# A hybrid streaming encoder: x loaded feature-major beside its rows, instead of transposed on TensorE

## The chip, the cores and the metric

The kernel runs on the 8 cores of one Trainium2 chip. The metric is the time of the slowest core in microseconds (us); an execution is compared by its device time. Each core has its engines: TensorE (PE; its weight loads are shown apart as PEld), VectorE (DVE), ScalarE (ACT), GpSimd (POOL) and SyncE (SP), which issues most DMAs. The engines run their own instruction streams in order and meet at semaphores.

## The reference

One layer, for one prompt of 4096 frames and 8 short streams of 16 frames:

```
xn   = rms_norm(h, ln_g)                       # over 1024 features, fp32
proj = xn @ w_in                               # 1024 -> q/k/v of group A, a, b, z_A, q/k/v/z of group B
A:  conv4 + silu, l2-normed q/k, decay g = -exp(a_log) * softplus(a + dt_bias), beta = sigmoid(b),
    gated delta rule in blocks of 64 frames, per-head rms norm, * silu(z_A)
B:  softmax attention over the own chunk of 64 and the 8 before, per-head norms and bias, * silu(z_B)
h = h + concat(A, B) @ w_out
h = h + sigmoid(h @ w_ple_gate) * rms_norm(p @ w_ple_proj, ple_norm_g)
```

Where the text speaks of a token's factor, it is `rsqrt(mean(x*x) + 1e-6)` of `rms_norm`: one number for each frame. The weights carry `ln_g`.

## The kernel before, in words

Each core owns 512 frames, and computes the state before them itself: its input is the prompt up to its own last frame, at the end of 4096 rows, with zeros ahead. The kernel has phases that end with a barrier of all engines. The first, `project_a`, is the one that changes. It takes the rows in 32 tiles of 128 frames and a last tile of 16 (the stream's frames), two tiles to a **block** of 256 columns, 16 blocks. For each block it computes `w_in.T @ x.T` for 8 groups of 128 output channels (12 in the last two blocks), the gates a and b, the convolution, SiLU and the products of keys with keys.

Products run in fp32r with operands split in a high part and a remainder: three products (`matmul3`, L76 to L78) for each of 8 feature slices, so 24 matmuls of 260 columns make one **group**. For this x must stand feature-major (`a_xT_hi`, `a_xT_lo`: 128 features on partitions, 8 slices, frames in columns).

A tile of x goes this way before the change: SP or ACT loads 128 rows (`a_x`, two buffers); ACT squares them with a sum for each row (`square`, L572); GpSimd makes the factor from the sum (`norm`, L510, L512); ACT multiplies the rows by it (`scale`, L577); PE transposes eight 128x128 squares into PSUM (`transposes`, L719, `a_psT`, one buffer for all tiles, so a tile's transposes wait until VectorE has taken the one before: `lo_ok`); ACT copies the high part out of it (`split_hi`, L587) and starts the next load of the buffer (L590); VectorE subtracts the remainder (`split_lo`, L802).

The order of everything is written out by hand. A block has eight **positions** (`POS = 8`, with one group at each while there are 8 groups), all engines walk the same list of blocks and positions, and at each position an engine does the group's part and then what tables (`x_steps`, `gate_steps`, `kk_at`, `solve_steps`) have put there. In `x_steps` a position of 8 or more is one of the next block. For each group ACT copies the newest tap from PSUM (L686), VectorE adds three taps (L811), ACT does SiLU two groups later (L601); PE may be four groups ahead (four `a_psG`).

Every two blocks give one **solve** of a triangular system, six in this phase. Its 30 steps on VectorE, two instructions each (`recurrence`, L823 a product and L826 a sum, both of SBUF tiles), lie from position 4 of one block to position 2 of the next, up to three between a group's convolutions and the others behind them; then come L874 and L878, and stores of the results (L415, L416). The text calls this block and a half the **heavy** stretch, the rest of the pair the **light** one. A new block's first product waits for the remainders of both its tiles, and the second of them is made by VectorE at position 5 of the block before.

## Time and profile before

| | us |
|---|---|
| median of 3 runs | 1547.64 (1546.36 to 1614.40) |
| the profiled execution | 1561.52 |
| its span on the slowest core, core 0 | 1559.7 |
| spans of the cores | 1533.0 to 1559.7 |
| mean granted clock of TensorE, cores 0 to 3 / 4 to 7 | 0.876 to 0.882 / 0.893 to 0.894 |

The profile is of one execution. Over the whole span PE is busy 86%, DVE 52%, ACT 43% and POOL 22%; the first 633 us are `project_a`. Busy times of PE are modelled, as its matmuls overlap: what a piece of its work costs is best read from the start of one to the start of the next. A granted clock of 1.00 is 2.4 GHz, 0.50 is 1.2 GHz.

### The profile page before, as it was taken

How to read it: one execution, taken by the hardware profiler on the slowest of the kernel's cores; microseconds unless marked ns; L12 is line 12 of the kernel's file. 1: busy time of each engine (PE TensorE's matmuls, PEld its weight loads, DVE VectorE, ACT ScalarE, POOL GpSimd, SP SyncE). 2: the span in 40 equal slices, each digit the busy share in tenths (PEclk: the TensorE clock that was granted, in tenths of full speed). 3: DMA queues.
4: the chain of work that ended last, by engine and by line, in shares of the span. 5: the costliest groups of instructions: out<-in, count | busy, mean ns of one | idle time of the engine just before them, and what ended most of it. 6: DMA issues, size and time to landing. Idle time of an engine off the chain costs nothing. (4 is left out here: it accounts for less than half of the span.)

```text
span 1559.7 us, 32426 instructions; the slowest of 8 cores (1533.0 to 1559.7 us)
## 1 busy us (share of the span) xinstructions
PE 1346.9 (86%) x13097; PEld 1131.0 (73%) x13097; DVE 816.6 (52%) x1754; ACT 672.5 (43%) x1227; POOL 338.1 (22%) x495
## 2 busy tenths in 40 slices
PE   4899898889898999458999799997888579979997
PEld 3899888878898899335776577765677336657886
DVE  4445969695969694134765357432343314644222
ACT  5768676757575754223222233322333123533111
POOL 5313121212121211103344321111335210000000
PEclk9999999998989999658999899999876658987887
DMA  7233342554666654681646877788470521352200
GB/s 184 77 99 86 94 86 82 86 79 89 90 132 119 157 78 97 159 225 46 182 130 173 163 205 203 196 158 236 122 170 29 193 54 43 94 183 84 61 27 16
DMA packets 260459, 186.69 MB, mean 120 GB/s; under 512 B 189733, under 2 KB 221605, under 8 KB 255958
## 3 DMA queue, kind: packets, MB, share of 16 engines
q1 hardware_dynamic: 247270, 159.11, 41.9%
q10 hardware_dynamic: 13040, 25.50, 6.9%
q8 instruction: 104, 1.70, 0.5%
q14 instruction: 45, 0.37, 0.1%
HBM read 132.51 MB, written 54.21 MB: 120 GB/s over the span
## 5 line engine op out<-in xcount | busy, mean ns | idle before, releaser
L76 PE MATMUL a_psG<-a_xT_hi,a_w_hi 128*128 128x260 f32 (+1 forms) x1088 | 329.4, 303 | 9.7 <-DVE a_xT_lo L802 6.6
L78 PE MATMUL a_psG<-a_xT_hi,a_w_lo 128*128 128x260 f32 (+1 forms) x1088 | 318.9, 293 | 0.0
L77 PE MATMUL a_psG<-a_xT_lo,a_w_hi 128*128 128x260 f32 (+1 forms) x1088 | 318.3, 293 | 0.0
L811 DVE SCALAR_TENSOR_TENSOR a_act<-a_psG,a_taps,a_act 128x256 f32<-128x256 f32 x408 | 195.5, 481 | 149.2 <-ACT a_act L686 142.5
L76 PEld LDWEIGHTS a_psG<-a_xT_hi,a_w_hi 128*128 128x128 f32 x1088 | 216.5, 199 | 17.3 <-DVE a_xT_lo L802 7.0
L77 PEld LDWEIGHTS a_psG<-a_xT_lo,a_w_hi 128*128 128x128 f32 x1088 | 217.1, 200 | 0.0
L78 PEld LDWEIGHTS a_psG<-a_xT_hi,a_w_lo 128*128 128x128 f32 x1088 | 216.3, 199 | 0.2 <-issue 0.2
L1474 ACT ACTIVATE d_vn<-d_psC 64x256 f32<-64x256 f32 x128 | 48.1, 377 | 312.4 <-PE d_psC L1680 300.9
L1713 PE MATMUL d_psX<-b_w_hi,b_xT_hi 128*128 128x512 f32 (+1 forms) x264 | 111.7, 423 | 7.8 <-DMA b_xT_lo<-xT 5.0
L1713 PE MATMUL d_psX<-b_w_lo,b_xT_hi 128*128 128x512 f32 (+1 forms) x264 | 112.4, 426 | 0.0
L1713 PE MATMUL d_psX<-b_w_hi,b_xT_lo 128*128 128x512 f32 (+1 forms) x264 | 111.6, 423 | 0.0
L1351 POOL TENSOR_TENSOR d_sgt<-d_S,d_gt 128x128 f32<-128x128 f32 x128 | 49.0, 403 | 244.4 <-DVE d_S L1796 244.0
L686 ACT ACTIVATE a_act<-a_psG,a_taps 128x256 f32<-128x256 f32 x136 | 62.9, 462 | 79.6 <-PE a_psG L78 79.5
L1680 PEld LDWEIGHTS d_psC<-d_r,d_UT 64*64 64x64 f32 x1024 | 70.8, 145 | 30.7 <-issue 19.5
L1656 PE MATMUL d_psC<-d_S,d_Kd 64*64 64x64 f32 x1024 | 49.7, 244 | 45.5 <-DVE d_S L1796 45.5
L1796 DVE TENSOR_TENSOR d_S<-d_sgt,d_psC 128x128 f32<-128x128 f32 x128 | 33.2, 286 | 106.0 <-PE d_psC L1689 80.0
L1656 PEld LDWEIGHTS d_psC<-d_S,d_Kd 64*64 64x64 f32 x1024 | 40.3, 151 | 66.6 <-DVE d_S L1796 53.3
L1680 PE MATMUL d_psC<-d_r,d_UT 64*64 64x64 f32 x1024 | 79.4, 232 | 8.2 <-DVE d_r L1786 8.1
L823 DVE TENSOR_TENSOR a_term<-a_U,a_near 128x30 f32<-128x30 f32 (+9 forms) x180 | 84.4, 469 | 3.3
L719 PE MATMUL a_psT<-a_ident,a_x 128*128 128x128 f32 (+1 forms) x264 | 39.7, 300 | 51.1 <-DVE a_xT_lo L802 36.8
L1786 DVE TENSOR_TENSOR d_r<-d_vt,d_psC 64x256 f32<-64x256 f32 x128 | 49.1, 416 | 58.5 <-PE d_psC L1656 53.7
L719 PEld LDWEIGHTS a_psT<-a_ident,a_x 128*128 128x128 f32 (+1 forms) x264 | 32.8, 156 | 54.8 <-issue 49.9
(381 smaller groups left out, 2738.9 us busy)
## 6 DMA issues: line engine op xcount, KB each, us to landing
d_conv_T<-qkvB SPq DMA_DIRECT2D x16, 1024.0 KB, 6.8
a_x<-in_x_prompt ACTq DMA_DIRECT2D x28, 512.0 KB, 3.7
qkvB<-a_act SPq DMA_DIRECT2D x14, 1024.0 KB, 4.2
b_xT_hi<-xT SPq DMA_DIRECT2D x24, 512.0 KB, 5.2
b_xT_lo<-xT SPq DMA_DIRECT2D x24, 512.0 KB, 6.5
b_stage<-in_w_in ACTq DMA_DIRECT2D x40, 256.0 KB, 5.1
d_krow<-krow SPq DMA_DIRECT2D x32, 256.0 KB, 7.1
rows_b<-b_rows SPq DMA_DIRECT2D x28, 256.0 KB, 5.1
```

The source lines that it names most:

```text
L76: nc.tensor.matmul(out, x_hi, w_hi, start=first, stop=False)
L77: nc.tensor.matmul(out, x_hi, w_lo, start=False, stop=False)
L78: return nc.tensor.matmul(out, x_lo, w_hi, start=False, stop=last)
L686: e.activation(act[b % 2][:, g, :], product_place(n, XN)[:, EDGE:], ACT.Copy, scale=taps[:, HALO, g:g + 1]).then_inc(newest, 1)
L719: last = nc.tensor.transpose(psT[:, k * n:(k + 1) * n], x_raw[t % 2][0:n, k * P:(k + 1) * P], ident[0:n, 0:n])
L811: v.scalar_tensor_tensor(out, product_place(n, XN)[:, first:first + N], taps[:, tap, g:g + 1], out, ALU.mult, ALU.add).then_inc(conv, 1)
L823: v.tensor_tensor(t, U[:, 0:j, j:j + 1].to_broadcast([P, j, length]), nears[n][:, j + 1:, j].unsqueeze(1).to_broadcast([P, j, length]), AL ...
L1351: g.tensor_tensor(sgt[:, two, :], S[n % 2][:, two, :], gt[:, n, two].unsqueeze(2).to_broadcast([P, 2, C]), ALU.mult)\
L1656: last = nc.tensor.matmul(psS[x][c, e, p - 2 * x, :], Kd[t % 2][rows_e, p, c], S[n % 2][rows_e, p, :], start=True, stop=True)
L1680: last = nc.tensor.matmul(psV[x][c, to], UT[t // 2 % UBUFS][c, t % 2, e * PAIRS + p, :], r[c, at], start=True, stop=True)
L1713: last = nc.tensor.matmul(psX[0:m, u % BANKS, :], x, w, start=at % PRODUCTS == 0, stop=at % PRODUCTS == PRODUCTS - 1)
L1786: v.tensor_tensor(heads(r[c, at]), heads(vt[t % 2][c, at]), psS[x][c], ALU.subtract).then_inc(v_r, 1)
```

## The change

The host hands x over a second time, feature-major for each tile (`in_xT_prompt`, 128 features by 8 slices by 128 frames; a change of layout only). ACT, PE, GpSimd and the load queues change their parts:

- A tile's rows are loaded into a buffer of their own (`x_rows`), by ACT, and serve only for the sum of squares. The feature-major tile goes into `x_raw`, also by ACT. The first four loads stay with SP.
- `norm` on GpSimd gets a third instruction: the identity times the factor of each partition, `diag` (128x128).
- PE multiplies a matrix of ones by `diag` (`spread_rstd`): each row of the result is the list of the 128 factors (`psN`). ACT copies it to SBUF (`take_rstd`).
- GpSimd multiplies `x_raw` (128x1024) by it (`scale`), in place.
- `split_hi` and `split_lo` read `x_raw` in SBUF instead of `a_psT`; the next load of `x_raw` waits for `lo_ok`.
- The tables put the parts at other positions, and the parts of the factor stand earlier than the loads of the feature-major tiles.

```diff
@@ the tables of project_a
-            even = (("square", 3), ("scale", 4), ("transposes", 7), ("hi", POS), ("lo", POS + 1), ("spill", POS + 3))
-            odd = (("square", 6), ("scale", POS), ("transposes", POS + 3), ("hi", POS + 4), ("lo", POS + 5), ("spill", POS + 7))
+            even = (("rows", 0), ("square", 1), ("norm", 1), ("spread", 4), ("take", 4), ("load", 3), ("scale", 6), ("hi", POS), ("lo", POS + 1),
+                    ("spill", POS + 3))
+            odd = (("rows", 2), ("square", 5), ("norm", 5), ("spread", POS), ("take", POS), ("load", 6), ("scale", POS + 2), ("hi", POS + 4),
+                   ("lo", POS + 5), ("spill", POS + 7))
...
@@ sync
+            for t in range(2):
+                sp.dma_start(first_rows[t], d.x_p[t * P:(t + 1) * P, :]).then_inc(rows_in[t], 16)
             load_x(0)
...
@@ gpsimd
                 pool.tensor_tensor(rstd[0:n, a:a + 1], var[0:n, a:a + 1], neg_half[0:n, a:a + 1], ALU.pow).then_inc(rstd_ok, 1)
+                pool.wait_ge(rstd_ok, t + 1)
+                if t:
+                    pool.wait_ge(spread, t)
+                pool.tensor_scalar(diag[0:n, 0:n], ident[0:n, 0:n], rstd[0:n, a:a + 1], None, ALU.mult).then_inc(diag_ok, 1)
+
+            def scale(t):
+                n = rows_of(t)
+                x = x_raw[t % 2][:, :, 0:n]
+                pool.wait_ge(x_in[t % 2], 16 * (t // 2 + 1))
+                pool.wait_ge(taken, t + 1)
+                pool.tensor_tensor(x, x, all_rstd[t % 2][:, 0:n].unsqueeze(1).to_broadcast([P, KT, n]), ALU.mult).then_inc(scaled, 1)
...
@@ scalar
+            def load_rows(t):
+                e.wait_ge(ssq_ok, t)
+                e.dma_start(x_rows[0:rows_of(t), :], d.x_p[t * P:(t + 1) * P, :] if t != SAMPLE else d.x_s).then_inc(rows_in[t % 2], 16)
+
+            def load(t):
+                e.wait_ge(lo_ok, t - 1)
+                e.dma_start(x_raw[t % 2][:, :, 0:rows_of(t)], d.xT_p[t] if t != SAMPLE else d.xT_s).then_inc(x_in[t % 2], 16)
+
...
-            def scale(t):
-                n = rows_of(t)
-                e.wait_ge(rstd_ok, t + 1)
-                e.activation(x_raw[t % 2][0:n, :], x_raw[t % 2][0:n, :], ACT.Copy, scale=rstd[0:n, t % 2:t % 2 + 1]).then_inc(scaled, 1)
+            def take_rstd(t):
+                e.wait_ge(spread, t + 1)
+                if t >= 2:
+                    e.wait_ge(scaled, t - 1)
+                e.activation(all_rstd[t % 2][:, 0:rows_of(t)], psN[:, 0:rows_of(t)], ACT.Copy).then_inc(taken, 1)
...
-                e.activation(hi, psT[:, 0:KT * n].rearrange("p (k n) -> p k n", k=KT), ACT.Copy).then_inc(hi_ok, 1)
+                e.activation(hi, x_raw[t % 2][:, :, 0:n], ACT.Copy).then_inc(hi_ok, 1)
...
@@ tensor
-            def transposes(t):
-                pe.wait_ge(scaled, t + 1)
+            def spread_rstd(t):
+                n = rows_of(t)
+                pe.wait_ge(diag_ok, t + 1)
                 if t:
-                    pe.wait_ge(lo_ok, t)
-                n = rows_of(t)
-                for k in range(KT):
-                    last = nc.tensor.transpose(psT[:, k * n:(k + 1) * n], x_raw[t % 2][0:n, k * P:(k + 1) * P], ident[0:n, 0:n])
-                last.then_inc(xT_ps, 1)
+                    pe.wait_ge(taken, t)
+                nc.tensor.matmul(psN[:, 0:n], all_ones[0:n, :], diag[0:n, 0:n], start=True, stop=True).then_inc(spread, 1)
...
@@ vector
-                v.tensor_tensor(lo, psT[:, 0:KT * n].rearrange("p (k n) -> p k n", k=KT), hi.bitcast(F32), ALU.subtract).then_inc(lo_ok, 1)
+                v.tensor_tensor(lo, x_raw[t % 2][:, :, 0:n], hi.bitcast(F32), ALU.subtract).then_inc(lo_ok, 1)
```

Two places show how the instructions move. The first is PE's order where block 4 ends and block 5 begins: the last products of position 7, and the first of the next block (`a_psK` are the products of keys with keys). Before:

```order
L78 MATMUL a_psG<-a_xT_hi,a_w_lo 128x260
L719 MATMUL a_psT<-a_ident,a_x 128x128 [waits a_lo_ok,a_scaled]
L719 MATMUL a_psT<-a_ident,a_x 128x128 x7
L750 MATMUL a_psK<-a_act 64x64 [waits a_kk_ok,a_silu]
L750 MATMUL a_psK<-a_act 64x64 x7
L76 MATMUL a_psG<-a_xT_hi,a_w_hi 128x260 [waits a_conv,a_edges,a_lo_ok]
```

And with the change:

```order
L78 MATMUL a_psG<-a_xT_hi,a_w_lo 128x260
L787 MATMUL a_psK<-a_act 64x64 [waits a_kk_ok,a_silu]
L787 MATMUL a_psK<-a_act 64x64 x7
L76 MATMUL a_psG<-a_xT_hi,a_w_hi 128x260 [waits a_conv,a_edges,a_lo_ok]
```

The eight transposes and their wait for the remainder (`a_lo_ok`) are gone there; the next block's first product has that wait in both.

The second is GpSimd's order over one block whose solve has no part on GpSimd. Before:

```order
L504 COPY a_xT_hi<-a_xT_hi 128x8x4 [waits a_grp_ok,a_lo_ok]
L504 COPY a_xT_lo<-a_xT_lo 128x8x4 [waits a_edges]
L518 TENSOR_SCALAR a_nx<-a_xa 16x256 [waits a_ab_s,a_edges]
L510 TENSOR_SCALAR a_var<-a_ssq 128x1 [waits a_ssq_ok]
L512 TENSOR_TENSOR a_rstd<-a_var,a_neg_half 128x1 [waits a_var_ok]
L521 TENSOR_SCALAR a_na<-a_u 16x256 [waits a_ab_s]
L523 TENSOR_SCALAR a_softplus<-a_na 16x256 [waits a_ab_g]
L525 TENSOR_TENSOR a_u<-a_softplus,a_u 16x256 [waits a_ab_g]
L529 TENSOR_TENSOR a_softplus<-a_ln_w,a_u 16x256 [waits a_ab_s,a_ab_g]
```

And with the change:

```order
L533 TENSOR_TENSOR a_x<-a_x,a_all_rstd 128x1024 [waits a_taken,a_x_in1]
L514 COPY a_xT_hi<-a_xT_hi 128x8x4 [waits a_grp_ok,a_lo_ok]
L514 COPY a_xT_lo<-a_xT_lo 128x8x4 [waits a_edges]
L539 TENSOR_SCALAR a_nx<-a_xa 16x256 [waits a_ab_s,a_edges]
L542 TENSOR_SCALAR a_na<-a_u 16x256 [waits a_ab_s]
L544 TENSOR_SCALAR a_softplus<-a_na 16x256 [waits a_ab_g]
L546 TENSOR_TENSOR a_u<-a_softplus,a_u 16x256 [waits a_ab_g]
L520 TENSOR_SCALAR a_var<-a_ssq 128x1 [waits a_ssq_ok]
L522 TENSOR_TENSOR a_rstd<-a_var,a_neg_half 128x1 [waits a_var_ok]
L526 TENSOR_SCALAR a_diag<-a_ident,a_rstd 128x128 [waits a_spread,a_rstd_ok]
L550 TENSOR_TENSOR a_softplus<-a_ln_w,a_u 16x256 [waits a_ab_s,a_ab_g]
L533 TENSOR_TENSOR a_x<-a_x,a_all_rstd 128x1024 [waits a_taken,a_x_in0]
```

The two scales (L533) stand at positions 2 and 6, the one at 2 ahead of the copies of the block's edge and of the gates.

## Rows read from the trace of the kernel before

**Rows 1.** Windows: PE, PEld, DVE, ACT, POOL busy us (instructions), granted clock, DMA share, GB/s
```profile
155.40:199.80 44.40, 37.22 (x318) 34.93 (x316) 42.19 (x97) 27.97 (x48) 7.92 (x13) 0.91 0.35 91
199.80:231.00 31.20, 31.09 (x277) 29.79 (x278) 16.20 (x36) 22.51 (x39) 8.95 (x12) 0.91 0.38 80
0.00:633.00 633.00, 561.82 (x4936) 534.40 (x4936) 436.73 (x951) 413.74 (x719) 151.23 (x214) 0.94 0.48 101
84.00:146.00 62.00, 62.00 (x599) 59.75 (x598) 32.14 (x67) 46.20 (x80) 15.07 (x24) 1.00 0.33 93
```

**Rows 2.** Waits of the first 640 us, the transposes': us in total, times, longest
```profile
PE a_psT L719 <- DVE a_xT_lo L802: 36.8, 17, 4.0
PE a_psT L719 <- ACT a_x L577: 14.3, 3, 10.0
```

**Rows 3.** Timeline of PE at transposes that wait for nothing: start us, us
```profile
114.68 1.04 PE L719 MATMUL a_psT<-a_ident,a_x 128*128 128x128 f32 x8
...
115.47 0.37 PE L76 MATMUL a_psG<-a_xT_hi,a_w_hi 128*128 128x260 f32 x1
```

**Rows 4.** Timelines of DVE and PE from block 4 to block 5 [idle before]
```profile
198.55 1.22 DVE L802 TENSOR_TENSOR a_xT_lo<-a_psT,a_xT_hi 128x1024 fp32r<-128x1024 f32 x1
...
199.91 1.94 PE L719 MATMUL a_psT<-a_ident,a_x 128*128 128x128 f32 x8 [3.05 <-DVE a_xT_lo L802]
201.78 1.12 PE L750 MATMUL a_psK<-a_act 64*64 64x64 f32 x16
...
202.83 0.58 PE L76 MATMUL a_psG<-a_xT_hi,a_w_hi 128*128 128x260 f32 x1
...
207.07 0.28 PE L76 MATMUL a_psAB<-a_xT_hi,a_w_ab_hi 128*32 128x256 f32 x1
```

**Rows 5.** The page's group of the convolutions, and timelines where DVE and POOL both run
```profile
L811 DVE SCALAR_TENSOR_TENSOR a_act<-a_psG,a_taps,a_act 128x256 f32<-128x256 f32 x408 | 195.5, 481 | 149.2 <-ACT a_act L686 142.5
...
151.35 1.23 DVE L870 TENSOR_TENSOR a_near<-a_near,a_betal 128x1024 f32<-128x1024 f32 x1
151.48 1.15 POOL L510 TENSOR_SCALAR a_var<-a_ssq 128x1 f32<-128x1 f32 x1 [3.94 <-ACT a_squares L572]
...
157.37 0.31 DVE L823 TENSOR_TENSOR a_term<-a_U,a_near 128x84 f32<-128x84 f32 x1
...
186.87 0.19 POOL L510 TENSOR_SCALAR a_var<-a_ssq 128x1 f32<-128x1 f32 x1 [3.72 <-ACT a_squares L572]
...
188.97 0.36 DVE L823 TENSOR_TENSOR a_term<-a_U,a_near 128x108 f32<-128x108 f32 x1
...
189.06 0.99 POOL L523 TENSOR_SCALAR a_softplus<-a_na 16x256 f32<-16x256 f32 x1
190.13 0.72 POOL L525 TENSOR_TENSOR a_u<-a_softplus,a_u 16x256 f32<-16x256 f32 x1
...
190.23 0.73 DVE L823 TENSOR_TENSOR a_term<-a_U,a_near 128x84 f32<-128x84 f32 x1
```

**Rows 6.** Single lines of POOL: count, ns min/median/max, first and last start
```profile
L495 POOL TENSOR_TENSOR a_w_lo<-a_act,a_w_hi x8: 1261/1284/1495, 15.4 to 51.3; 128x512 fp32r<-128x512 f32 x8
L536 POOL TENSOR_TENSOR a_decay<-a_args x6: 1916/1917/1922, 134.8 to 510.7; 128x1024 f32<-128x1024 f32 x6
```

**Rows 7.** Timeline of PE in the start and at tile 4
```profile
25.30 0.42 PE L76 MATMUL a_psG<-a_xT_hi,a_w_hi 128*128 128x260 f32 x1
25.52 0.42 PE L77 MATMUL a_psG<-a_xT_lo,a_w_hi 128*128 128x260 f32 x1
...
62.47 1.97 PE L719 MATMUL a_psT<-a_ident,a_x 128*128 128x128 f32 x8 [3.90 <-ACT a_x L577]
64.37 1.12 PE L750 MATMUL a_psK<-a_act 64*64 64x64 f32 x16
```

**Rows 8.** The loads of x and the solves' stores, with times to landing
```profile
L590 ACTq DMA_DIRECT2D a_x<-in_x_prompt x28: 334/334/372, 46.3 to 530.8; - x28
...
DMA to landing us min/median/max: 2.0/3.8/16.9
...
L416 SPq DMA_DIRECT2D rows<-a_near x6: 3079/7612/10787, 197.7 to 574.7; - x6
...
DMA to landing us min/median/max: 11.8/15.0/18.6
```

More of the change, by code:

```diff
@@ L215, in project_a @@
         scaled = ph.sem("a_scaled")
-        xT_ps = ph.sem("a_xT_ps")
+        rows_in = [ph.sem(f"a_rows_in{i}") for i in range(2)]
+        diag_ok, spread, taken = ph.sem("a_diag_ok"), ph.sem("a_spread"), ph.sem("a_taken")
         hi_ok = ph.sem("a_hi_ok")
@@ L272, in put @@
                 x_steps[b, x].append((kind, t))
-        for t, steps in ((2, (("square", 0), ("scale", 1), ("transposes", 2), ("hi", 3), ("lo", 4))),
-                         (3, (("square", 2), ("scale", 3), ("transposes", 5), ("hi", 5), ("lo", 6)))):
+        for t, steps in ((2, (("square", 0), ("norm", 0), ("spread", 1), ("take", 1), ("scale", 2), ("hi", 3), ("lo", 4))),
+                         (3, (("rows", 1), ("square", 2), ("norm", 2), ("spread", 3), ("take", 3), ("scale", 4), ("hi", 5), ("lo", 6)))):
             for kind, x in steps:
@@ L548, in step @@
                     for kind, t in x_steps[b, x]:
-                        if kind == "square":
+                        if kind == "norm":
                             norm(t)
+                        elif kind == "scale":
+                            scale(t)
                         elif kind == "edge":
@@ L559, in _ @@
             norm(1)
+            scale(0)
+            scale(1)
             for m in range(HALVES):
@@ L695, in step @@
                     for kind, t in x_steps[b, x]:
-                        if kind == "square":
+                        if kind == "load":
+                            load(t)
+                        elif kind == "rows":
+                            load_rows(t)
+                        elif kind == "square":
                             square(t)
-                        elif kind == "scale":
-                            scale(t)
+                        elif kind == "take":
+                            take_rstd(t)
                         elif kind == "hi":
@@ L770, in step @@
                     for kind, t in x_steps[b, x]:
-                        if kind == "transposes":
-                            transposes(t)
+                        if kind == "spread":
+                            spread_rstd(t)
                     if ("product", b) in gate_steps[b, x]:
```

57 lines of the change are left out of this document (33 added, 24 removed).

## The prediction

> **What bounds the kernel now.** I read the page first, then the windows, then what TensorE and VectorE wait for, then both engines instant by instant around one boundary between blocks. The change touches the first phase alone, project_a, which fills the first 633 us of 1559.7. In it the windows [rows 1] show two kinds of stretch. From 84 to 146 us TensorE is busy all the time: it is the bound, and VectorE is half idle. From 155.4 to 199.8 us VectorE is busy 42.2 of 44.4 us and TensorE only 37.2: there VectorE is the bound, because it works off the triangular recurrence of a pair of blocks beside its convolutions. From 199.8 to 231 us TensorE is the bound again (31.1 of 31.2). There are six such pairs of blocks, one for each solve, 75 us apart; the six stores of the solves show the count and, from 197.7 to 574.7 us, the distance [rows 8]. A change in TensorE's work pays in full in the first kind of stretch and not in the second, and one on VectorE the other way round.
>
> The transposes that go away cost most where they are waited for: TensorE stood idle 36.8 us before them for VectorE (17 times) and 14.3 us for ScalarE's scaling (3 times) [rows 2]. One might book all of it as gain. The boundary at 199.8 us shows why not [rows 4]. VectorE's remainder of tile 11 runs from 198.55 to 199.77 us; TensorE waits 3.05 us for it, does eight transposes (1.87 us until 201.78), the key products (1.05 us), and then starts the next block at 202.83. But the first product of that block waits for the same remainder itself. Take the transposes away and the wait passes to the product: what is saved is only what stood between them.
>
> **The change part by part**, against the profiled execution's own 1561.5 us (13.9 us above the median of 1547.6).
>
> *a. Transposes out, spread in, where nobody waits.* Eight transposes cost 0.79 us of TensorE (114.68 to 115.47) [rows 3]. A spread is one f32 product of 128 columns. Lower bound: one transpose, 0.1 us; upper: as long as the 16 records of key products at the low clock, 1.05 us [rows 4]. A real f32 product should cost two to four of the transposes' 0.1 us: 0.3 us. Of 33 tiles 17 + 3 were waited for [rows 2], so 13 remain, at 0.5 us: -6.5 us.
>
> *b. The boundary after each heavy pair.* From the end of the remainder (199.77) to the end of the first group (207.07) 7.3 us pass [rows 4]. Afterwards the key products stand before the wait, and only the group is left. It starts after an idle time, and at the low clock two products start 0.22 us apart (25.30 and 25.52) [rows 7], so 24 of them take up to 5.2 us; before, the group took 4.24 because transposes and keys had used up part of the slow time. I take 5.0: -2.3 us, six times. Bounds: -2.1 (all of the group slow) and -3.1 (as long as before).
>
> *c. GpSimd scales: what that does to VectorE.* GpSimd gets a 128x1024 tensor_tensor for each tile. Nearest rows: 128x512 takes 1.28 us, and 128x1024 with two broadcast inputs 1.92 [rows 6]; here only one input is broadcast, so I take twice the first less one start (0.19, as the one-column op has it), 2.4 us. GpSimd is busy 151 of 633 us [rows 1] and has the time. But VectorE doesn't run free beside it: a product of 84 elements took 0.31 us alone and 0.73 us beside a GpSimd tensor_tensor that ran from 190.13 to 190.85, and ended just after it; GpSimd's one-element op took 1.15 us instead of 0.19, until VectorE's 1024-element op ended [rows 5]. Beside a GpSimd tensor_scalar, a VectorE op was hardly longer (0.36 us for 108 elements, where 84 take 0.31 alone). So tensor_tensor blocks while it runs. Of the three scales in a heavy stretch (positions 6, 2, 6), two fall among the recurrence's ops, which read SBUF twice; between them stand single convolutions, which read PSUM and are free (L811, 481 ns [rows 5]; I count 0.3 us as cover). The third comes when VectorE is at convolutions and the remainder, about level with it. Two by 2.1 us is 4.2; the diagonals (three tensor_scalars) and the third scale 0.4; 0.6 of the 2.2 us that VectorE isn't busy [rows 1] absorb some. I take +4.0 us per pair. Lower bound 0, if the scales find VectorE at convolutions; upper: three scales and three diagonals of 0.5 us in full, 8.7. A gain is excluded, as VectorE loses no work: the remainder now reads SBUF, and a 128x1024 op on SBUF takes 1.23 us [rows 5], as long as the remainder from PSUM [rows 4].
> The Trainium skill (SBUF — State Buffer, Who interferes with whom) states that a VectorE instruction with two SBUF inputs and a GpSimd instruction that reads SBUF exclude each other for the whole instruction, whoever starts first. By that rule diagonals count like scales and a pair pays nearer 8.7 us than 4.0, which speaks against the change; the tensor_scalar row above doesn't bear out that half of it.
>
> *d. The start.* Four loads instead of two stand ahead of the weights, SP issues two more, the factor and the scaling now pass GpSimd, TensorE, ScalarE and GpSimd again, and two scales (4.8 us) stand on GpSimd ahead of its first weight remainder, which has a stage to free. Nothing hides these wholly, since the first block takes weights as they come; the most is the two scales and two issues of 0.33 us [rows 8], 5.5 us, the least 0: +3. Against it stands tile 4, for whose scaling TensorE waited 3.90 us at 62.47; its transposes then took 1.90 us [rows 7]. At most both go, and the slow clock after them: I take -5 (bounds 0 and -7), since keys and SiLU still stand there. Together -2.
>
> *e. Without a price here.* ScalarE loses 33 scalings and gets 33 takes of an eighth of the elements and 33 more load issues of 0.33 us on its queue [rows 8]: less work, but no gain, as neither stretch has it as its bound (28.0 us busy of 44.4, 22.5 of 31.2 [rows 1]). Its new waits for the remainder (load at positions 3 and 6) come behind its waits for VectorE's convolutions of nearly the same positions, so the copies queued behind them are held little. 16.8 MB more are read; mean transfer share is 0.48 [rows 1]. The rows of an even tile are now loaded one position before its square. Between lie, in a light block, the gate product, one set of keys and a group, 64 matmul records; 599 took 62 us [rows 1], so some 6.6 us, against a median landing of 3.8 us but a worst of 16.9, when the solve's stores (landing after 15.0 us) are under way [rows 8]. If ScalarE stands there, four PSUM buffers (96 matmuls, 10 us) cover it.
>
> **Sum:** a -6.5, b 6 x -2.3 = -13.8, c 6 x +4.0 = +24, d -2: +1.7 us, or 1563 in the profiled terms and **1549 us** as a median.
>
> **The rivals.**
> 1. *The scales cost little* (GpSimd gets between, or its op is shorter). For it: in the light blocks VectorE has half its time free. Then c is 0 to +1 per pair: -22 to -16 us, about 1529; with b at -3.1 and d at -5, -30, and the edge of 2%. Chance 0.25, of which 0.08 are beyond 2%.
> 2. *The shared access becomes the bound* (the other side). In 155.4 to 199.8 us VectorE has 2.2 us of slack, and what blocks it moves the remainder of tile 11 and with it the block. With 8.7 us per pair: 52 - 22 = +30, about 1577; from 8.9 us per pair it is slower by over 2%. By the skill's rule named above this would be the likely end. Against it: the tensor_scalar row. Chance 0.22, of which 0.13 beyond 2%.
> 3. *The rows come late*: ScalarE stands at the square after each heavy block, diagonal, spread, scale and split follow. With a landing of 16.9 us it is 10.3 us late; 10 are covered, so mostly nothing, and six times 2 us if not: 1561. Chance 0.08, 0.01 beyond.
> 4. *All the waits go*: the transposes (33 x 0.79 = 26 us) and 51 us of waits: 1471. The boundary at 199.8 speaks against it, since the product waits for the same. Chance 0.03.
>
> **How the numbers follow.** The forecast (1535 to 1565) has 0.42. A measurement of this kernel tells about 2%, 31 us, from no change. Faster by over 2%: 0.08 + 0.03 = 0.11, and 0.01 for a start better than I think: 0.12. Slower: 0.13 + 0.01 = 0.14. Within: 0.74. The range leaves 0.1 on each side: down to 1522 (rival 1 with part of its best), up to 1578 (rival 2 near full).
>
> **What would show it.** Windows around the new 155 to 200 us: VectorE busy still over 90%, the stretch about 4 us longer, its recurrence ops with single ones of 1 to 2.5 us beside GpSimd's scale. PE: no wait for the remainder in mid-block, the first product of a block waiting for it, no transposes. POOL: 32 scales of about 2.4 us, longer beside VectorE. Block 1 should start before 65 us. Wrong it would be if scales run over 3.5 us or hold the gate chain behind them on GpSimd, if a spread costs over 1 us, or if ScalarE waits for rows for more than 5 us in all.

## The result, and the profile after it

The changed kernel takes 1590.1 us (median of 4 runs, 1589.23 to 1626.04) against 1554.7 for the kernel before on the same chip: 1.0226 times as long, 95% interval 1.0155 to 1.0297. The profiled executions are 1589.2 and 1561.5 us. The forecast was 1549 us, within 2%, in a range up to 1578. It was slower, and outside the range.

Ratios leave out the executions in a slower state of the chip, such as those of 1626.04 and, before, 1614.40 us. Totals of single runs scatter here by more than the effects in question. So the phases are compared in the traces, by the first record of TensorE's gate product (a_psAB) of a block, as the median of the eight cores, in us:

```
                          gates 0  gates 1  gates 3  gates 15  six pairs  next phase
before                      37.7     74.9    136.4     591.2     455.5      650.8
changed                     49.4     86.7    145.7     624.8     479.0      683.8
difference                 +11.8    +11.8     +9.3     +33.6     +23.5      +33.0
```

"Six pairs" is the way from the gates of block 3 to those of block 15, and "next phase" its first product. What follows takes 891.5 us, 896.8 before. So the loss is 33 us in the first phase: 11.8 in the start, where -2 was forecast, and 23.5 in the six pairs, where about +4 to +10 was (c less b, and part of a). Between the gates of blocks 1 and 3 the change gained 2.5.

The windows of the changed kernel's slowest core, with the columns of [rows 1]:

```profile
0.00:666.00 666.00, 542.58 (x4738) 518.35 (x4738) 479.52 (x953) 387.16 (x720) 258.49 (x281) 0.92 0.53 122
162.00:206.00 44.00, 36.50 (x305) 34.76 (x303) 39.88 (x80) 22.77 (x42) 16.73 (x18) 0.88 0.34 92
84.00:146.00 62.00, 62.00 (x597) 59.76 (x596) 39.51 (x65) 40.35 (x79) 27.38 (x34) 1.00 0.48 134
```

TensorE has 19 us less to do in its phase than in [rows 1] and yet stands idle 123 us of 666 (71 of 633 before). VectorE has two instructions more and is busy 43 us more: its instructions have become longer. Between 84 and 146 us TensorE is still never idle.

The costs that the forecast put on single instructions, from single lines of the changed kernel (count, ns min/median/max, first and last start):

```profile
L533 POOL TENSOR_TENSOR a_x<-a_x,a_all_rstd x33: 463/2377/2795, 14.4 to 601.9; 128x1024 f32<-128x1024 f32 x32, 128x128 f32<-128x128 f32 x1
L757 PE MATMUL a_psN<-a_diag,a_all_ones x66: 257/275/582, 12.7 to 593.0; 128*128 128x128 f32 x64, 16*128 16x16 f32 x2
L839 DVE TENSOR_TENSOR a_xT_lo<-a_x,a_xT_hi x33: 272/1218/2718, 18.3 to 617.0; 128x1024 fp32r<-128x1024 f32 x32, 128x128 fp32r<-128x128 f32 x1
```

The scale takes 2.38 us (forecast 2.4), and the remainder is as long from SBUF as it was from PSUM. A spread has two records, which overlap each other and the next product.

And TensorE's and ScalarE's waits in the first 680 us:

```profile
ACT a_act L633 <- DVE a_act L848: 96.2, 44, 6.0
...
PE a_psG L76 <- DVE a_act L848: 36.0, 17, 3.5
...
PE a_psN L757 <- POOL a_diag L526: 32.8, 3, 12.7
PE a_psK L787 <- ACT a_act L633: 31.8, 6, 7.5
```

These take the place of the 51 us of [rows 2]. The first is the SiLU's wait for convolutions. The second is new in size (3.7 us before, on core 5): a product waits for its PSUM buffer, which VectorE's convolutions still hold. The third lies in the start. The fourth is the key products' wait for the keys' SiLU (L633), once per pair. It was 7.0 us in all before, on core 5, 1.2 at most. ScalarE itself waited for rows at its squares:

```profile
ACT a_x_rows L606 <- DMA a_x_rows<-in_x_prompt: 12.2, 5, 5.1
```

The prediction had named more than 5 us of this as a sign of being wrong.

### The profile page after: what moved, and what is told of

Its sections match the earlier page's. It is cut to its first block and busy times, and to the rows that moved or that the text cites. A ratio compares the mean times of both kernels' runs of the same rounds, so it can differ in the third digit from the quotient of the medians.

```text
span 1587.4 us, 32226 instructions; the slowest of 8 cores (1568.6 to 1587.4 us)
## 1 busy us (share of the span) xinstructions
PE 1319.8 (83%) x12899; PEld 1105.0 (70%) x12899; DVE 858.0 (54%) x1754; ACT 645.2 (41%) x1227; POOL 445.4 (28%) x562
## 5 line engine op out<-in xcount | busy, mean ns | idle before, releaser
L76 PE MATMUL a_psG<-a_xT_hi,a_w_hi 128*128 128x260 f32 (+1 forms) x1088 | 333.9, 307 | 55.0 <-DVE a_act L848 36.0
L77 PE MATMUL a_psG<-a_xT_lo,a_w_hi 128*128 128x260 f32 (+1 forms) x1088 | 322.6, 297 | 0.0
L78 PE MATMUL a_psG<-a_xT_hi,a_w_lo 128*128 128x260 f32 (+1 forms) x1088 | 322.5, 296 | 0.0
L76 PEld LDWEIGHTS a_psG<-a_xT_hi,a_w_hi 128*128 128x128 f32 x1088 | 220.6, 203 | 64.1 <-DVE a_act L848 39.9
L77 PEld LDWEIGHTS a_psG<-a_xT_lo,a_w_hi 128*128 128x128 f32 x1088 | 221.4, 203 | 0.0
L78 PEld LDWEIGHTS a_psG<-a_xT_hi,a_w_lo 128*128 128x128 f32 x1088 | 220.7, 203 | 0.0
L633 ACT ACTIVATE a_act<-a_act 128x256 f32<-128x256 f32 x136 | 56.3, 415 | 96.6 <-DVE a_act L848 96.2
L860 DVE TENSOR_TENSOR a_term<-a_U,a_near 128x30 f32<-128x30 f32 (+9 forms) x180 | 93.4, 519 | 3.3
L520 POOL TENSOR_SCALAR a_var<-a_ssq 128x1 f32<-128x1 f32 (+1 forms) x33 | 7.7, 232 | 285.6 <-ACT a_x_rows L606 276.1
```

Source lines behind the costliest of these rows:

```text
L76: nc.tensor.matmul(out, x_hi, w_hi, start=first, stop=False)
L77: nc.tensor.matmul(out, x_hi, w_lo, start=False, stop=False)
L78: return nc.tensor.matmul(out, x_lo, w_hi, start=False, stop=last)
L633: e.activation(act[b % 2][:, g, :], act[b % 2][:, g, :], ACT.Silu).then_inc(silu, 1)
L860: v.tensor_tensor(t, U[:, 0:j, j:j + 1].to_broadcast([P, j, length]), nears[n][:, j + 1:, j].unsqueeze(1).to_broadcast([P, j, length]), AL ...
```

## Where the time goes in a pair of blocks

In each trace the time from one block's first gate product to the next block's was taken for blocks 4 to 13, as the mean over the blocks of one kind and the median of the cores. An odd block holds the solve's near part and start (positions 0 to 3) and the first recurrence steps; the even one after it holds the rest.

```
us per block                       even    odd
before                             39.4   35.2
changed                            40.4   38.0
changed, scale cut to one element  36.4   40.9   (run 2)
  and squares at 3 and 6           38.2   34.4   (run 11)
squares at 3 and 6 alone           40.9   35.6   (run 10)
```

With the scale gone the even block gains 3.0 us against the kernel before, somewhat more than the 2.3 of (b), and the odd one loses 5.7. That loss can't come from the scale's work. It shows in ScalarE's order. First the kernel before on its slowest core, core 0, from the convolution's start at position 2 of block 3 on (start us, us, and in brackets the idle time before it):

```profile
141.96 0.47 ACT L686 ACTIVATE a_act<-a_psG,a_taps 128x256 f32<-128x256 f32 x1 [0.83 <-PE a_psG L78]
142.45 1.28 ACT L601 ACT_TABLE_LOAD   x1
...
150.26 1.04 ACT L572 ACTIVATE a_squares<-a_x 128x1024 bf16<-128x1024 f32 x1
...
152.61 2.11 ACT L648 ACTIVATE a_U<-a_near 128x1024 f32<-128x1024 f32 x1 [1.21 <-DVE a_near L870]
...
161.00 0.42 ACT L601 ACTIVATE a_act<-a_act 128x256 f32<-128x256 f32 x1
```

Then the same block of the changed kernel (core 5):

```profile
152.02 1.06 ACT L606 ACTIVATE a_x_rows<-a_x_rows 128x1024 f32<-128x1024 f32 x1
...
154.89 0.45 ACT L721 ACTIVATE a_act<-a_psG,a_taps 128x256 f32<-128x256 f32 x1
...
165.95 2.11 ACT L680 ACTIVATE a_U<-a_near 128x1024 f32<-128x1024 f32 x1 [2.68 <-DVE a_near L907]
...
173.50 0.42 ACT L633 ACTIVATE a_act<-a_act 128x256 f32<-128x256 f32 x1
173.97 0.68 PE L787 MATMUL a_psK<-a_act 64*64 64x64 f32 x16 [3.79 <-ACT a_act L633]
```

From position 2 to the keys' SiLU ScalarE and VectorE hand work to each other with hardly a gap: 19.0 us before (141.96 to 161.00), 18.6 after (154.89 to 173.50). Five loads of an activation table, of 1.28 us each, are a third of it. TensorE, at 2.9 us a group, is then two positions ahead and waits at the key products. So this chain, not TensorE, sets the end of an odd block, and what makes its start late makes the block longer.

Before, both squares lay outside of what can delay that start: the one at position 3 filled ScalarE's wait for VectorE's near (gap 1.21). Now the even tile's square stands at position 1, ahead of the chain. Its own length does little harm: in the block above its rows had landed, and position 2 began 0.15 us after the group's last product. The harm comes where it has to wait for them, as in block 13 of the same core:

```profile
543.42 1.06 ACT L606 ACTIVATE a_x_rows<-a_x_rows 128x1024 f32<-128x1024 f32 x1 [5.06 <-DMA a_x_rows<-in_x_prompt]
...
546.29 0.46 ACT L721 ACTIVATE a_act<-a_psG,a_taps 128x256 f32<-128x256 f32 x1
```

There position 2 was 5.75 us late. Over the six odd blocks, as sums per core (median of the cores), with the wait counted for squares ahead of position 2, and the chain as the median of one block:

```
us                                position 2 late   wait for rows   position 2 to key products
before                                  0.3              0                 19.5
changed                                12.3              9.7               19.1
scale cut to one element (run 2)       19.3             18.2               18.6
odd square back (run 5)                 3.8              2.6               19.1
both squares back (run 10)              2.7              0                 18.5
and scale cut (run 11)                  0.8              0                 18.5
```

In 12 of the changed kernel's 48 odd blocks (eight cores) the square hardly waited, and there position 2 was 0.15 us late at the median, 0.35 at most. In the others the delay is the wait, plus at most 0.7 us. ScalarE came to the square 2.7 to 3.9 us after it had asked for the rows, and they landed after 3.4 to 11.0 us (medians 2.75 and 4.0). TensorE's wait at the key products is no measure of the loss by itself: in run 11 it still waits 21.0 us there on core 5, with odd blocks shorter than before, since without transposes it arrives sooner.

## The experiments

**1. The start: factors of tiles 2 and 3 while the weights load.** Squares 2 and 3 go behind weight pieces 7 and 11, norm 2 behind GpSimd's piece 5 and norm 3 behind its last, and their spreads to positions 0 and 1. Of the edit, the table:

```
-        for t, steps in ((2, (("square", 0), ("norm", 0), ("spread", 1), ("take", 1), ...
-                         (3, (("rows", 1), ("square", 2), ("norm", 2), ("spread", 3), ("take", 3), ...
+        for t, steps in ((2, (("spread", 0), ("take", 0), ("scale", 2), ("hi", 3), ("lo", 4))),
+                         (3, (("spread", 1), ("take", 1), ("scale", 4), ("hi", 5), ("lo", 6)))):
```

> The factors of tiles 2 and 3 are made early: ScalarE squares them between weight pieces 7 and 11, GpSimd makes the diagonal of tile 2 behind its second weight remainder and that of tile 3 behind its fifth, and TensorE spreads them at positions 0 and 1. Theory (the start costs some 15 us because TensorE, in order, stands at these two spreads for 12.0 and 8.2 us until GpSimd's diagonals): both waits fall under 2 us, block 1 starts 12 to 17 us earlier than in the changed kernel, 1573 to 1578 us against 1590. Rival (the start is bound by loads, 1.5 MB more ahead of and among the weights): the waits turn up before the first block's products instead, and the gain is under 4 us.

Gates 0 at 45.3 us, gates 1 at 79.0, gates 3 at 138.1, the six pairs 480.3: 7.7 us of the start's 11.8 gone by gates 1 where 12 to 17 were expected, and nothing in the pairs. In total 1.0198 times the kernel before (1.0052 to 1.0343). The wait before tile 2's spread is gone, but tile 3's spread waited 7.05 us and tile 4's 5.6 (core 5). The changed kernel's own rows, of PE, ACT and POOL, show what was late:

```profile
42.36 1.04 ACT L606 ACTIVATE a_x_rows<-a_x_rows 128x1024 f32<-128x1024 f32 x1
42.55 1.56 POOL L503 TENSOR_SCALAR a_act<-a_act,a_lnT 128x512 f32<-128x512 f32 x1 [2.27 <-ACT a_w_hi L629]
44.20 1.27 POOL L505 TENSOR_TENSOR a_w_lo<-a_act,a_w_hi 128x512 fp32r<-128x512 f32 x1
45.55 0.56 POOL L520 TENSOR_SCALAR a_var<-a_ssq 128x1 f32<-128x1 f32 x1
...
47.25 0.61 POOL L526 TENSOR_SCALAR a_diag<-a_ident,a_rstd 128x128 f32<-128x128 f32 x1
...
47.92 0.80 PE L757 MATMUL a_psN<-a_diag,a_all_ones 128*128 128x128 f32 x2 [11.96 <-POOL a_diag L526]
```

The rows of tile 2 were in SBUF at 18.9 us, but the square stood behind ScalarE's weight pieces, the norm behind GpSimd's, and TensorE stood 11.96 us before one spread, with block 0's products queued behind it. Tile 3 repeats it (8.19 us at 67.07).

**2. The scale cut to one element**, so that x stays unscaled but for it.

```
-                pool.tensor_tensor(x, x, all_rstd[t % 2][:, 0:n]...to_broadcast([P, KT, n]), ALU.mult).then_inc(scaled, 1)
+                pool.tensor_tensor(x[:, 0, 0:1], x[:, 0, 0:1], all_rstd[t % 2][:, 0:1], ALU.mult).then_inc(scaled, 1)
```

> GpSimd's scale multiplies one column of the tile instead of 1024, so x stays nearly unscaled (this part of the computation is left out); all waits and positions stay. Theory (in each heavy stretch two scales block VectorE's recurrence, 2.75 and 1.85 us beyond its own time, and others a little): no recurrence op is longer than in the kernel before by over 0.5 us, each pair is 3 to 4.6 us shorter, with 2 to 5 us at the start 20 to 30 us in all: 1560 to 1570. Rival (the pairs are longer because of late rows, or because ScalarE's SiLU comes late): the pairs lose under 1.5 us each, 1580 or more.

Six pairs at 468.3 us (-10.7, or 1.8 a pair where 3 to 4.6 were expected), gates 1 at 83.3 (-3.4); 1.0081 times the kernel before (1.0022 to 1.014). TensorE's waits of the phase on core 5:

```profile
PE a_psK L787 <- ACT a_act L633: 30.9, 6, 7.1
PE a_psG L76 <- DVE a_act L848: 21.2, 14, 2.2
```

The wait for PSUM buffers shrinks, the key products' wait stays (31.8 us in the changed kernel). The pairs are still 12.8 us longer than before, without the scale and without transposes. ScalarE waited 14.8 us for rows in this run, 7.5 at most, and each wait in the pairs lies just under 22 us ahead of a long wait of the key products: it is the square at position 1.

**3. Both at once.**

> Both edits together (x nearly unscaled, as in the run with one column). Theory: the two costs add, 32 to 45 us less than the changed kernel, 1545 to 1558, so what the change would bring without start and blocking is about nothing to 10 us against the kernel before. Rival (one hides the other): the gain is no more than the larger of the two alone, 1560 or more.

Gates 1 at 75.9 us, six pairs 469.1. The two effects add, and the loss in the pairs is no heritage of the start. But they come to 19.6 us by the next phase (664.2), not to 32 to 45; in total 1.0136 times the kernel before (0.9975 to 1.0297).

**4. The start's spreads later**, at positions 2 and 5, with nothing else moved.

> Tiles 2 and 3 keep the order of their parts but stand later: spread at positions 2 and 5 (instead of 1 and 3), scale 3 and 6, split 4 and 7, remainder 5 and 7. Theory (TensorE's queue stands behind a factor that GpSimd can't have yet): with more groups ahead of each spread both waits shrink, 8 to 14 us less than the changed kernel, 1576 to 1582; a part may come back as a wait of block 1 for the remainder of tile 3. Rival (weights late): under 3 us.

Gates 0 at 39.9 us, 9.5 earlier, gates 1 at 81.2, gates 3 at 140.4. So the products of block 0 did wait behind the spreads for nothing. But by gates 1 only 5.5 us of the start's 11.8 are gone (3.3 on cores 4 to 7 alone): block 1's first product then waits 5.0 us for a remainder (core 5), as the tiles themselves are late, and run 1 had got back more. At the next phase nothing of it is left (683.7 us), and in total it is 1.0195 times the kernel before (1.0031 to 1.036).

**5. Only the odd tile's square back** to its old position 6.

```
-            odd = (("rows", 2), ("square", 5), ("norm", 5), ...
+            odd = (("rows", 2), ("square", 6), ("norm", 6), ...
```

> The change with one thing moved: ScalarE squares the odd tile's rows (and GpSimd makes their factor) at position 6 of a block instead of 5, where the kernel before squared; the rows are still asked for at position 2. Measure: the six pairs of blocks, from the gates' products of block 3 to those of block 15, median of the cores (before 455.5 us, changed 479.0). Theory A (in the blocks with the solve, ScalarE's chain of near, start, SiLU, key products sets the end; at position 5 the square stands in that chain with its 1.25 us and with its wait for the rows, 1 to 5 us; at position 6 it falls into ScalarE's own wait for VectorE): the blocks with the solve lose the 2.9 us that they gained, the pairs take 461 to 469 us and the waits of the key products before SiLU fall from 31.8 us in all to under 12. Theory B (the keys are late because GpSimd's scales hold VectorE): no change, 477 to 481 us.

A miss, of my first guess at which square was in the way: six pairs at 487.7 us, 8.7 more. The odd blocks did gain (38.0 to 36.2), but the even ones lost 3.9, and products waited 18.3 us for remainders (5.6 in the changed kernel, core 5). The odd tile's factor, which is spread at position 8, had become late; which of its steps comes last was not followed further.

**6. The same with the scale cut to one element** (x stays unscaled).

> The same move, with GpSimd's multiplication of x cut to one element (x is then left unscaled but for it). Theory A: with both causes away the forecast's own gain shows: six pairs at 437 to 447 us (before 455.5; with the square at position 5 this kernel took 468.3), both kinds of block below the kernel before. Theory B or an unknown third cause: 460 us or more.

Six pairs at 462.7 us (458.3 on cores 0 to 3 alone), not 437 to 447, and the key products' wait still there (36.9 us on core 5). That spoke for a cause at another place, and the waits before the square some 22 us ahead of it pointed to position 1.

**7 and 8. GpSimd's part by itself, in the kernel before.** One more instruction per tile at positions 6 and 10 on data that nobody reads: a multiplication of two tensors (7), or by a constant (8).

```
+  pool.tensor_tensor(extra[:, :, :], extra[:, :, :], extra_factor[:, :]...to_broadcast([P, KT, P]), ALU.mult)   # 7
+  pool.tensor_scalar(extra[:, :, :], extra[:, :, :], 1.0, None, ALU.mult)                                   # 8
```

> The kernel before, with one more GpSimd multiplication per tile, of two SBUF tensors of 128x1024, on data that nobody reads, at positions 6 and 10, where the change scales. If such an instruction holds up VectorE's instructions that read two tensors in SBUF, some of those in the solve grow from 1.2 or 0.5 us to 2.4 to 3.1, and the six pairs take 463 to 479 us against 455.5; if the change's loss came from its new order alone, 455 to 458.

> The same with a GpSimd multiplication by a constant (one SBUF input instead of two), of the same size. If it is GpSimd's use of SBUF as such that holds VectorE, the excess per microsecond beside it is as in the kernel with two inputs; if it is the second input, VectorE's instructions beside it keep their length (within 0.1 us) and the six pairs take 455 to 458 us. The instruction itself: 1.2 to 1.4 us if it goes by columns as the weight's remainders do, against 2.4 for two inputs.

Six pairs at 496.2 us (+40.7) and 475.4 (+19.9), more than expected of both, and the one-input instruction took 2.77 us, not 1.2 to 1.4. Timelines of core 5, of 7 and then of 8:

```profile
161.74 2.60 DVE L830 TENSOR_TENSOR a_term<-a_U,a_near 128x108 f32<-128x108 f32 x1
161.78 2.36 POOL L557 TENSOR_TENSOR a_extra<-a_extra,a_extra_factor 128x1024 f32<-128x1024 f32 x1
```

```profile
160.56 1.28 DVE L830 TENSOR_TENSOR a_term<-a_U,a_near 128x108 f32<-128x108 f32 x1
160.61 2.76 POOL L557 TENSOR_SCALAR a_extra<-a_extra 128x1024 f32<-128x1024 f32 x1
...
162.16 0.26 DVE L833 TENSOR_TENSOR a_U<-a_U,a_term 128x108 f32<-128x108 f32 x1
...
162.73 0.38 DVE L830 TENSOR_TENSOR a_term<-a_U,a_near 128x130 f32<-128x130 f32 x1
```

An instruction of 0.33 us grows by 2.27 us beside the two-input one, by nearly all of that one's length, and by 0.95 beside the one-input one, though this runs 0.4 us longer. The one-input instruction held at most one VectorE instruction each time, at its own beginning: 17 of them grew by 0.76 to 0.99 us on core 5, and 36 with two SBUF inputs that began over 0.2 us after it kept their length within 0.02 us. The last two lines are such. Three such hits a solve make 6.7 and 2.9 us, and the pairs grew by 6.8 and 3.3 each: in a heavy stretch a blocked microsecond of VectorE passes to the end in full. The Trainium skill (SBUF — State Buffer, Who interferes with whom) says that a VectorE instruction with two SBUF inputs and a GpSimd one that reads SBUF shut each other out. By that rule both should hold it for their whole length: the two-input run agrees (2.27 us of 2.36), the one-input run doesn't (0.95 of 2.76, and nothing for those that began later), and the measurement stands. The prediction's "whoever starts first" isn't borne out either: in both pairs of rows VectorE's record starts 0.04 to 0.05 us before GpSimd's, and it is the one that grows.

In the changed kernel two scales a pair hit the recurrence:

```profile
176.72 0.74 POOL L550 TENSOR_TENSOR a_softplus<-a_ln_w,a_u 16x256 f32<-16x256 f32 x1
176.90 3.10 DVE L863 TENSOR_TENSOR a_U<-a_U,a_term 128x184 f32<-128x184 f32 x1
177.43 2.36 POOL L533 TENSOR_TENSOR a_x<-a_x,a_all_rstd 128x1024 f32<-128x1024 f32 x1
...
192.79 2.34 POOL L533 TENSOR_TENSOR a_x<-a_x,a_all_rstd 128x1024 f32<-128x1024 f32 x1
...
193.15 2.40 DVE L860 TENSOR_TENSOR a_term<-a_U,a_near 128x234 f32<-128x234 f32 x1
```

**9. The rows asked for earlier**: those of a block's first tile at position 6 of the block before.

> The change with one thing moved: the rows of a block's first tile are asked for at position 6 of the block before, not at position 0, one position ahead of their square at position 1. Theory A (ScalarE stands at that square until the rows land, 1 to 5 us in a block with the solve, and all that it does for the solve comes later by as much): the waits before the square (9.2 us in the six pairs on the slowest core) go, and the pairs take 466 to 473 us against 479.0. Theory B (other work is late too, so that the rows only seem to be): 477 to 481.

Another miss: 483.4 us. In the odd blocks the load lands later by as much as it is asked for earlier: 12.4 us after the request instead of 4.0, where ScalarE's turn comes after 11.0 instead of 2.75 (medians of 48 on the eight cores). For all of core 5's row loads, in this run and in the changed kernel (issue to landing, us min/median/max):

```profile
DMA to landing us min/median/max: 3.4/4.8/19.6
```

```profile
DMA to landing us min/median/max: 2.2/3.9/9.2
```

The one of 19.6 us was asked for at 527.1 us, between the solve's stores (near on SyncE from 524.7 us) and its loads of beta, and the square waited 8.5 us for it. The waits for rows were 14.4 us in all, not 0 (12.2 in the changed kernel). What holds the load back was not followed further.

**10. Both squares back**, at positions 3 and 6, with what hangs on them: spreads at 6 and 9, even scale at 7, odd rows asked for at 3.

```
-            even = (("rows", 0), ("square", 1), ("norm", 1), ("spread", 4), ("take", 4), ("load", 3), ("scale", 6), ...
+            even = (("rows", 0), ("square", 3), ("norm", 3), ("spread", 6), ("take", 6), ("load", 3), ("scale", 7), ...
-            odd = (("rows", 2), ("square", 5), ("norm", 5), ("spread", POS), ("take", POS), ...
+            odd = (("rows", 3), ("square", 6), ("norm", 6), ("spread", POS + 1), ("take", POS + 1), ...
```

> The change with both squares and norms back where the kernel before has them, at positions 3 and 6 (spreads at 6 and 9, scales at 7 and 10, rows asked for at 0 and 3). Theory A: neither square stands ahead of the solve's chain of ScalarE; the one at position 3 lies in ScalarE's own wait for VectorE. The blocks with the solve's start fall by 3 to 5 us, the blocks after them keep the scales' loss; six pairs at 459 to 470 us (the changed kernel 479.0, the kernel before 455.5). Theory B (the squares' place counts for nothing): 477 to 481.

Six pairs at 468.6 us (-10.4), the odd block at 35.6; position 2 is 9.6 us less late in sum, and the square no longer waits ahead of it. On core 5 the key products' wait falls from 31.8 to 18.0 us:

```profile
PE a_psK L787 <- ACT a_act L633: 18.0, 6, 3.0
...
ACT a_U L680 <- DVE a_near L907: 7.3, 6, 1.2
```

**11. The same with the scale cut to one element** (x stays unscaled).

> The same places, with GpSimd's multiplication of x cut to one element (x stays unscaled but for it). Theory A, with the scales' hold on VectorE and the squares both away: six pairs at 436 to 446 us, which is the forecast's gain from the transposes alone (455.5 less 13 unwaited sets' 6.5 and six boundaries' 13.8, plus spreads). If a third cause is left, more than 450.

Six pairs at 446.1 us, 9.4 below the kernel before: what the transposes gave once both delays were out.

Runs 10 and 11 split the loss: 455.5 less 9.4 for the transposes is 446.1; the scales' work adds 22.5 (468.6), and the squares' place and their rows 10.4 (479.0). The split depends on the order: by run 2 it is 22.2 for the squares and their rows (446.1 to 468.3) and 10.7 for the scales. One at a time from the changed kernel, the scale gave back 10.7 and the squares 10.4, both together 32.9: each delay hides part of the other. With the scales gone the rows land later in the odd blocks (7.2 us after the request at the median, for 4.0), and the square waits 18.2 us for them instead of 9.7; why they do was not followed further.

**12 and 13. What can be saved of the idea.** Early factors as in 1, the first rows asked for on ScalarE's queue, squares as in 10, and the scale on VectorE, straight from the spread factors in PSUM (two banks, no copy).

```
+                v.wait_ge(spread, t + 1)
+                v.tensor_tensor(x, x, psN[t % 2][:, 0:n]...to_broadcast([P, KT, n]), ALU.mult).then_inc(scaled, 1)
```

> All of it together: factors of tiles 2 and 3 made during the weights' load, the first two tiles' rows asked for by ScalarE's queue and not ahead of x on SyncE's, squares at 3 and 6, and the scale by VectorE straight from the spread factors in PSUM (two banks), so that neither GpSimd nor ScalarE's copy takes part. Each block then costs VectorE 2 x 1.0 to 1.3 us more of its own time, and nothing holds it. Theory A: six pairs at 443 to 457 us, start to the gates of block 0 at 38 to 42 us (before 37.7, changed 49.4), the whole kernel within 10 us of the kernel before on either side. If VectorE's own time is what bounds the even blocks, pairs at 460 to 470.

> The kernel with all of it together (squares at 3 and 6, early factors, VectorE scaling straight from PSUM) once more, now with its time. By its trace its first phase ended 4.3 us before that of the kernel before: 0.99 to 1.00 of its time. If the totals lie apart by more than 1.5% either way, the phases behind the first, which are the same in both, have moved, and the milestones will show it.

In two profiles: gates 0 at 46.0 and 45.7 us (38 to 42 expected), gates 1 at 75.1 and 75.5, gates 3 at 133.9 and 134.4, six pairs 450.9 and 451.7, the next phase 4 us before that of the kernel before. Time: 1550.8 us, the median of 13 executions, **0.9931 times the kernel before, 0.9895 to 0.9967**. It is the quickest version of this study that leaves nothing out. The first phase accounts for 4 us of that, or 0.3%; the rest lies in phases that the edit doesn't touch. The late gates 0 cost nothing, since gates 1 were where they had been. The scale's line on its slowest core:

```profile
L833 DVE TENSOR_TENSOR a_x<-a_x,a_psN x33: 281/1206/1222, 13.7 to 579.2; 128x1024 f32<-128x1024 f32 x32, 128x128 f32<-128x128 f32 x1
```

It is never longer than 1.22 us. That agrees with the same section of the Trainium skill, by which a VectorE instruction with at most one SBUF input, outside its two-port modes, does not contend with GpSimd.

**14. Shorten ScalarE's chain by the odd tile's hi copy**, one position later, in the kernel of 13.

```
-  ("hi", POS + 4), ("lo", POS + 5)
+  ("hi", POS + 5), ("lo", POS + 6)
```

> The same kernel, with the odd tile's hi copy (ScalarE, 1.05 us) and lo one position later (13 and 14 instead of 12 and 13). Theory A (the key products at the end of a block with the solve's start wait for ScalarE's chain from near to the keys' SiLU, in which this copy stands): their wait falls from 3.03 us to 1.9 to 2.1, six of them; the six pairs take 443 to 446 us against 450.9, the whole kernel 4 to 7 us less than without the move. Theory B (the keys wait for something else that ends at the same time, or VectorE, which makes lo later, is late next): the wait stays or another of its length takes its place, the pairs within 2 us of 450.9.

TensorE's waits of 140 to 600 us on core 5:

```profile
PE a_psG L76 <- DVE a_xT_lo L826: 34.4, 11, 4.3
PE a_psG L76 <- DVE a_act L842: 19.8, 9, 3.4
PE a_psK L774 <- ACT a_act L617: 12.5, 6, 2.1
```

The key products' wait falls from 3.0 to 2.1 us as theory A has it, and the way from position 2 to them from 18.5 to 17.5: they do wait for that chain. But next the block's first product waits 4.3 us for the remainder that now comes later. Six pairs at 460.5 us instead of 451.7, 1.0044 times the kernel before (1.0001 to 1.0088), against 0.9931. Right on the mechanism, wrong on what it is worth.

**15. The kernel of 13 with the scale on GpSimd.**

> The same kernel as the first, but with the scale on GpSimd and ScalarE's copy of the spread factors, as in the change. It tells what GpSimd's place costs by itself. Theory A (its two-input multiplication holds VectorE's two-input work for nearly its whole length): six pairs at 466 to 471 us as with the squares moved alone, against 450.9; and the start to the gates of block 1 is 79 to 82 us against 75.1. If the two are alike, it was the squares and the early factors that made the first kernel quick.

Gates 1 at 79.0 us, six pairs 465.7, against 75.5 and 451.7. GpSimd's place costs 3.5 us in the start and 14.0 in the pairs, beyond the 2.4 us a block that VectorE spends itself.

## Why the prediction was wrong, point by point

*a. Transposes nobody waits for: right, and a little better.* From the gates of block 1 to those of block 3 it took 59.0 us instead of 61.5, and in the odd blocks of every run without transposes the group with the unwaited set is 0.65 to 0.8 us shorter, where 0.5 was forecast.

*b. The boundary: wrong in size, and in part in kind.* Without scale and with the squares in place the pairs gain 1.2 us in the even and 0.8 in the odd block, 9.4 in all six (446.1 against 455.5), though 13.8 were booked for the even boundary alone, with more from (a) on top. From an even block's last group to the next block's first product it takes 6.2 us in run 11 instead of 8.0. But the set in the block's middle had a wait for the remainder too, and taking it away gave nothing: positions 3 to 5 take 13.4 us instead of 13.3, as the products there now wait for VectorE's convolutions. At the end of an odd block the key products wait for ScalarE's SiLU. The prediction looked at one boundary of two: of the 20 sets that were waited for it priced six, at even blocks' ends, and tile 4's in the start. It put the others at nothing without a reason; they gave little, but other waits took their place.

*c. The scales: right in mechanism; in size only where nothing else delays the block.* VectorE's recurrence grew by 4.6 us a pair (core 5), forecast 4.0 from [rows 5]; the hits were two a pair, of 2.75 us (0.5 of it a softplus just ahead of the scale) and 1.85. The pairs lost 3.75 each by it between runs 11 and 10, but only 1.8 in the changed kernel as it stands (run 2). In the kernel before's own places and order the same instruction cost 6.8 a pair (run 7).

*d. The start: wrong in sign,* +11.8 for -2, the largest single part of the miss. It priced the scales and the load issues ahead of the weights. It did not follow tiles 2 and 3, whose squares and norms stand behind all the weight pieces on ScalarE and GpSimd, with TensorE's in-order queue behind the spread: 7.7 us (run 1). The scales on GpSimd are about 3.5 more (runs 13 and 15), inside the forecast's 0 to 5.5.

*e. "Without a price here": the step that failed in the pairs.* It put nothing on ScalarE's wait at the even tile's square, on two grounds. The rows would have some 6.6 us to land, counted in TensorE's records; ScalarE, which has to wait, was there after 2.75 us at the median. And four PSUM buffers would cover a wait. They cover one only where nothing behind it is needed sooner, and the keys' SiLU was: the chain of 19 us to it has no slack in an odd block, whatever ScalarE's share of busy time (28.0 of 44.4 us). So the waits, 9.7 us a core, went through to the end. Price: 10.4 us (run 10 against the changed kernel), or 22.2 with the scales out of the way (run 11 against run 2).

Rival 2 (slower by the shared access) had the sign, but its mechanism carried no more than (c). Rival 3 (rows late) had the mechanism of (e) and about its size, 12 us for six times 2, against 12.3 us of lateness. It came by it in another way, from a landing of 16.9 us less 10 us of cover, where the landings were 11.0 us at most and nothing was covered; it was given 0.08.

The miss of 26 us in the profiled terms (1589.2 for 1563) adds up, within the scatter between cores, as 14 from the start, 10 from the squares' place and rows, and 8 from the transposes (11.9 us in blocks 1 to 15 instead of the 20.3 of a and b), less 1.5 at the scales (by runs 10 and 11) and 5 by which the later phases came out shorter.

## What to carry to other kernels

Before moving a step of an engine that is "not the bottleneck", lay out that engine's order between two hand-overs and look for its gaps: a step that sits in a gap is free there. Ahead of a chain without slack, a step that waits for something of its own, here a load, passes that wait on in full. Count the time that a load has in the order of the engine that needs it, not of the busiest one. For each boundary ask who is waited for after the wait that you remove; here the two kinds of block had two answers. A value that every product must pass by on an in-order queue has to be ready early in the slowest place, the start, where its producers are queued behind other work; and an operand in PSUM lets VectorE do itself what would hold it up on GpSimd.

## What the runs showed of the hardware that was not expected

- A GpSimd tensor_scalar of 128x1024 f32 took 2.77 us, longer than a tensor_tensor of that size (2.37), and it is not harmless: it lengthened by 0.76 to 0.99 us one VectorE instruction with two SBUF inputs at its beginning, and none of 36 that began over 0.2 us later beside it (run 8). The prediction had judged it free by a short one.
- A row load of 512 KB asked for earlier can land as late: 19.6 us when it was asked for among a solve's stores, 4.8 at the median of that run.
- One f32 product of 128 columns on TensorE is two records of 0.28 us each, and it moves what is behind it by less than the 0.3 us estimated: in 162 of 192 spreads without a wait (changed kernel, eight cores) the next product started 0.14 us after the spread.
- Loads of an activation table took 1.28 us each on ScalarE, and five of them stood in the 18.6 us chain that set the end of an odd block.
